# Two more slots in the weight ring of a hybrid decoder layer, in place of 8 KB of DMA descriptor memory

### What does this kernel compute?

```python
h = rms_norm(x, norm_mix)
b_a, c_a, u_a, u_p, q_x, g_a, g_p, g_x = split(h @ w_in)      # 1024 columns each
y_a = (b_a * causal_depthwise_conv(c_a * u_a, conv_w)) @ w_conv_out
y_p = (multiscale_causal_pool(u_p) per-group @ w_pool) * pool_scale
y_x = memory_cross_attention(q_x, rms_norm(mem), w_kv) @ w_xattn_out   # 256 memory tokens, 4 heads
merged = sigmoid(g_a)*y_a + sigmoid(g_p)*y_p + sigmoid(g_x)*y_x
x = x + merged @ w_out
h = rms_norm(x, norm_ffn)
x = x + (silu(h @ w_gate) * (h @ w_up)) @ w_down
out = rms_norm(x, norm_final)
```

### What was edited?

The number of slots goes from 12 to 14, and the program is built with 8,192 bytes of memory for DMA descriptors, half of the default. The slot of each tile, and the tile whose last use a load waits for, are worked out from RING in `ring_places`; the order of loads and all products stay as they are.

```diff
-RING = 12
+RING = 14
...
 def build_program():
-    known = emit(bass.Bass("TRN2", target_bir_lowering=False), None)
-    nc = bass.Bass("TRN2", target_bir_lowering=False)
+    known = emit(bass.Bass("TRN2", target_bir_lowering=False, dynamic_dma_scratch_size=8192), None)
+    nc = bass.Bass("TRN2", target_bir_lowering=False, dynamic_dma_scratch_size=8192)
     assert emit(nc, known) == known
     return nc
```

### Where does the old version spend its time?

The page is one execution under the profiler, slowest core; times in us unless marked ns, Lnnn a source line. Parts: engine busy times, 40 slices in busy tenths (PEclk is TensorE's granted clock), DMA queues, the critical chain, the costliest instruction groups (busy, mean ns, idle before and its releaser), DMA issues.

```text
span 1103.6 us, 15012 instructions; the slowest of 8 cores (1099.9 to 1103.6 us)
## 1 busy us (share of the span) xinstructions
PE 1084.0 (98%) x5398; PEld 525.6 (48%) x5398; DVE 612.1 (55%) x734; ACT 366.8 (33%) x616; POOL 79.1 (7%) x153
## 2 busy tenths in 40 slices
PE   6999999999999999999999999999999999999997
PEld 3666555454544444444444444444444444444444
DVE  5535455365665655654447675466636556666223
ACT  5434343424212233232112132244433244444111
POOL 2101100100011010000000010030000000000000
PEclk9999999999999999999999999999999999999999
DMA  8999793379488979364134277499999744510222
GB/s 240 175 181 184 108 229 58 84 168 158 86 143 215 262 160 184 75 126 100 34 58 81 43 125 157 168 172 171 172 174 248 172 114 79 94 20 1 82 106 99
DMA packets 78920, 146.37 MB, mean 133 GB/s; under 512 B 46571, under 2 KB 46571, under 8 KB 78592
## 3 DMA queue, kind: packets, MB, share of 16 engines
q0 software_dynamic: 21456, 77.64, 42.0%
q1 hardware_dynamic: 57392, 67.78, 21.9%
HBM read 185.27 MB, written 23.07 MB: 189 GB/s over the span
## 4 chain that ended last, share of the span: by engine, by line
PE 92%; DVE 3%; ACT 2%; issue 1%; DMA 1%; SPq 0%; DVEq 0%; ACTq 0%
PE ps L358 68%; PE ps L495 23%; ACT tmp L655 1%; DVE tmp L952 1%; DMA arena<-x 1%; DVE tmp L1023 1%; ACT tmp L713 0%; PE ps L371 0%; DVE smx L1053 0%; ACT hA L655 0%; ACT L655 0%; DVE hb L955 0%; DVE tmp L1147 0%; DVE tmp L1135 0%; DVE arena L1093 0%
## 5 line engine op out<-in xcount | busy, mean ns | idle before, releaser
L358 PE MATMUL ps<-arena,ring 128*128 128x512 bf16 (+1 forms) x1600 | 330.7, 366 | 0.2 <-ACT tmp L655 0.2
L655 ACT ACTIVATE tmp<-ps 128x1024 f32<-128x1024 f32 (+4 forms) x224 | 184.1, 842 | 296.8 <-PE ps L358 232.1
L952 DVE TENSOR_TENSOR tmp<-ps,tmp 128x512 f32<-128x512 f32 (+3 forms) x154 | 139.3, 907 | 194.9 <-PE ps L358 176.8
L358 PEld LDWEIGHTS ps<-arena,ring 128*128 128x128 bf16 x1600 | 156.5, 98 | 169.9 <-issue 0.5
L358 PE MATMUL ps<-hA,ring 128*128 128x512 bf16 (+4 forms) x1088 | 202.1, 344 | 3.0 <-ACT hA L655 2.5
L358 PE MATMUL ps<-arena 128*128 128x512 bf16 (+1 forms) x854 | 181.6, 374 | 0.0
L358 PEld LDWEIGHTS ps<-hA,ring 128*128 128x128 bf16 x1088 | 105.9, 98 | 92.9 <-issue 4.9
L495 PE MATMUL ps<-hA,ring 128*128 128x512 bf16 x528 | 128.3, 379 | 1.7 <-DVE tmp L952 1.7
L358 PEld LDWEIGHTS ps<-arena 128*128 128x128 bf16 x854 | 83.6, 98 | 96.3
L952 DVE TENSOR_TENSOR arena<-tmp 128x1024 bf16<-128x1024 f32 x68 | 83.3, 1226 | 51.2 <-ACT tmp L655 48.0
L952 DVE TENSOR_TENSOR tmp<-tmp 128x1024 f32<-128x1024 f32 (+7 forms) x64 | 70.2, 1097 | 41.5 <-ACT tmp L655 36.5
(11 more groups left out here) (90 smaller groups left out, 687.1 us busy)
## 6 DMA issues: line engine op xcount, KB each, us to landing
ring<-w_in POOLq DMA_DIRECT2D x48, 512.0 KB, 13.1
ring<-w_gate_up POOLq DMA_DIRECT2D x44, 512.0 KB, 8.5
arena<-x SPq DMA_DIRECT2D x32, 512.0 KB, 7.4
tmp<-x_scr SPq DMA_DIRECT2D x24, 512.0 KB, 6.2
x_scr<-arena SPq DMA_DIRECT2D x16, 512.0 KB, 6.4
out<-tmp SPq DMA_DIRECT2D x15, 512.0 KB, 2.9
arena<-w_down POOLq DMA_DIRECT2D x11, 512.0 KB, 34.6
ring<-w_kv POOLq DMA_DIRECT2D x8, 512.0 KB, 16.7
```

Source lines behind the costliest of these rows:

```text
L358: ins = engine.matmul(o, l, r, start=s0, stop=s1)
L655: return engine.activation(out=out, in_=in_, func=func, **kw)
L952: return engine.tensor_tensor(out=out, in0=in0, in1=in1, op=op)
```

### What were the times without the change?

| what | value |
|---|---|
| median of 3 runs | 1106.08 us |
| lowest, highest | 1104.81, 1276.63 us |
| the profiled execution: its own time | 1105.11 us |
| its span on the slowest core (core 3) | 1103.6 us |
| spans of all cores | 1099.9 to 1103.6 us |
| TensorE busy (matmuls) | 1084.0 us, 98% |
| VectorE, ScalarE, GpSimd busy | 612.1, 366.8, 79.1 us |
| queue of the casting loads (q0) | 77.64 MB, 42.0% of 16 engines' span |
| all other transfers (q1) | 67.78 MB, 21.9% |

### What was predicted before the run?

The prediction took TensorE to bound the kernel, its matmuls busy for 1084.0 of 1103.6 us. It summed 0 gained and 0 to 2 us lost to 1106 us, with a range of 1101 to 1113 us.

### What happened to the run time?

The edit cost 0.98% of the run time.

The change makes the kernel slower by about 1%: 1115.15 us (median of 4 runs, 1113.97 to 1119.73) against 1105.44 us (median of 4 runs of the kernel before), a ratio of 1.0098 with a 95% interval of 1.008 to 1.0117. That is within the 2% band and outside the predicted range of 1101 to 1113 us. In some executions one die's cores run at a lower granted clock and the time is 2 to 20% longer; a median here counts such runs (one of the four before, none after), a ratio leaves them out.

A forecast was written before the change was run, and what follows sets the result against it.

The forecast's parts named there:

- a deeper ring: Weight-tile loads: it can only give back time in which TensorE waits for a weight tile; no listed wait, 0 gained.
- The start-up: Loads from 24.01 us: two w_q_t tiles leave at about 29 us, may delay memory rows or gains; 0 to 2 us lost.
- The halved descriptor memory: Load issue on GpSimd: any stall there is absorbed by 866 us of waiting, so nothing reaches the end.
- One reading: Start-up, GpSimd's timeline before the change: ten loads go out in a row from 24.01 us on.
- that wait gets shorter and pays nothing: GpSimd's waits of 610.3 and 256.0 us for TensorE to release a slot: two more slots shorten them, 0 gained.
- The way to the other side: Dense start-up: scarce descriptor memory delays issues, TensorE waits some 2.5 us for each of ten loads, 1131 us; chance 0.05.

### Why was the prediction wrong?

**What it got right.** TensorE bounds the kernel, no listed wait of it before or after is for a weight tile, and a deeper ring had nothing to give: GpSimd still stands for 615.0 and 237.8 us until TensorE has released a slot. The start-up, where the prediction placed its loss of 0 to 2 us, lost nothing that shows: the wait for the gains went from 2.8 to 3.0 us. The halved descriptor memory is innocent as far as it was tested: with 12 slots, and plain copies in place of the DMA transposes, it took 1105.24 us against 1105.38 us without it. One reading was off by one, without effect: from 24.01 us nine loads go out in a row, not ten; the tenth is the one at 23.49 us.

**The step that failed.** The prediction was 1106 us, and 1115.15 us was measured. It said of the earlier loads "that wait gets shorter and pays nothing", and summed up 0 gained and 0 to 2 us lost. It priced them by the waits that TensorE already had, and looked for collisions only in the first 30 us. A load that leaves early has a price where another transfer with little slack is under way, and such a transfer is not in a list of waits, because it is still in time. Here it was the chain of eight DMA transposes that bring the attention probabilities of the first half to TensorE, one after the other, from 102 to 176 us. On core 1 of the kernel before, the last three began at 159.41 us and the last packet of the eighth ended at 175.54 us, some 7 us before TensorE came at 182.73 us. This slack could have been read beforehand.

**The main cause of the measured outcome** is one wait of TensorE for that chain. With 14 slots four weight loads leave between 152 and 163 us in place of two between 159 and 163 us, while the fourth transpose is in flight. On the slowest core that transpose takes 26.46 us, where before it and the issue of the next took 10.17 us together; the last lands at 192.71 us; TensorE stands still for 10.11 us, then works for a few microseconds at 0.50 of full clock, which costs 1.43 us more. Together these are the 11.5 us by which that core's span grew. In the profiled execution four cores waited 4.9 to 10.1 us and are the slow ones (1107.9 to 1113.4 us); the other four waited 0.7 us or less and took 1099.7 to 1103.0 us. The program ends with its slowest core, so a collision that hits half of the cores costs in full. Before, the fourth transpose moved its packets 6.5 to 8.4 us ahead of the weight loads of this stretch, and a transpose alone takes 3.08 us; after, it had 6.0 and 6.6 us on two cores, and 2.4 us or less on the six others. Part of the loss of head start comes from the loads that now leave from 112 us on and delay the second transpose and what is queued behind the third; how much was not tested.

**How far it is shown.** That the wait is the loss is read from the two traces, one execution each. That the times of the loads make such a wait is shown with plain copies for the transposes, doubled for these eight tiles: 12 slots took 1105.89 us (ratio to the kernel before 1.0014), 14 slots 1111.81 us (1.0059), with waits up to 6.6 us for the same product; 12 slots with the halved memory alone had 1.0014 again. With 14 slots and all loads sent back to their old times the ratio was 1.0031, with an interval of 1.0017 to 1.0044 that still touches both, and 1108.08 us against 1107.12 us for 12 slots with the same memory on the same chip: most of the loss is gone, but three of nine runs still took 1110 to 1113 us, so a part of it may stay, and its cause is open. Undoubled copies lost nothing with 14 slots (1104.78 us), so a true transpose adds something: from 160 to 168 us the DMA engines moved 99 GB/s with a transpose beside the loads, and 238 GB/s with a copy. Why a transpose at times slows both so much is open, and how far the fourth transpose was ahead of the loads does not tell all: of the six cores where it was 2.4 us or less, two hardly waited, one of them with 1.2 us, where cores with 1.2 and 1.7 us waited 6.5 and 5.0 us. The two parts of the change were not tried alone with true transposes, so the halved memory as a partner of the loss is not excluded there. Two of 31 runs of the kernel before, taken beside the plain copies, had a single core at 1112.7 and 1109.3 us and all others at 1104.6 us or less; no trace shows whether that is the same collision.

**The way to the other side.** The prediction's strongest way to a slowdown, an issue stalled by scarce descriptor memory, did not happen: eleven loads in a row went out in 5.8 us (24.33 to 30.14 us), some 0.53 us each, as before. The slowdown came from the opposite, loads that were issued too soon.

### What carries over to other kernels?

A deeper prefetch is not free where nobody waits for it: it moves bytes, and the question is what they move onto. Before deepening a ring, list the dependent chains of small transfers (transposes, reloads, stores before reloads), read how long before its consumer each one lands, and compare that slack with what the loads beside it would cost. Holding back a few loads moves the burst elsewhere (four held loads took one wait from 6.6 to 1.8 us and brought another of 5.6 us), so a schedule of loads is judged as a whole, on the slowest core.

### What did the runs show of the hardware that was not expected?

Two queues shared the DMA engines for long stretches, and in these, packets of 256 bytes and of 4 KB were served about one for one. This is counted from the packet records of the traces, in slices of 4 us, without the few packets of 4 bytes:

```
kernel, core, slice              4 KB packets, casting loads   256 B packets, SyncE's queue
before, 1, 132 to 136 us         146                           134
14 slots, copies, 3, 112 to 116  159                           177
before, 1, 116 to 120 us         3                             1047
after, 1, 188 to 192 us          0                             1707
after, 1, 116 to 120 us          55                            232
after, 1, 160 to 164 us          61                            131
```

The first row is a true transpose beside loads, the second a plain copy. A tile of 1,024 such packets advances by some 177 in 4 us in such a stretch, an estimate of 23 us for a whole tile, and by 1,047 to 1,707 in 4 us with the engines almost or wholly to itself. There the price of sharing goes by the number of packets and not by bytes, which makes a transfer of small packets the one that suffers. The Trainium skill says, in DMA: Bandwidth & Descriptors, section Queues, rings and completion order, that each DMA engine takes turns between its queues packet by packet, a packet there being a group of descriptors, typically 9 to 17. The even counts of 159 and 177 fit turns of equal length; whether a packet record of the trace is such a group or one descriptor, no run here shows. Nor is it one for one always: in the kernel with 14 slots and plain copies, on core 1 from 162 to 164 us, 768 packets of 256 bytes passed beside 58 of 4 KB.

The last two rows, also with a true transpose beside the loads, are another matter: the loads get only 55 and 61 packets through, and the packets themselves were slow (those of 4 KB took 741 ns on average at 116 to 120 us, against 384 ns in the 4 us before). It was worst from 157 to 161 us on core 1 after: 12 packets of 4 KB and 62 of 256 bytes in 4 us. Taking turns does not explain this, and no run here does.

The outcome also hung on very little: in one and the same execution, on cores running the same program, the fourth and fifth transposes took 27.84 us (core 1) or 11.14 us (core 6), where the fourth had a head start of 0.6 or 1.2 us over the weight loads.
